# Three of 16 scale-and-offset tiles on VectorE, and half of the transposes of h behind query tile 1, in a hybrid decoder step with expert retrieval

**Trace summary.** One profiled execution on the slowest core, in us unless ns is written; L12 is line 12 of the kernel. 1 busy time (PEld: TensorE's weight loads), 2 busy tenths in 40 slices (PEclk: granted clock), 3 DMA queues, 4 the chain that ended last, 5 costly groups with the idle time before them and its releaser, 6 DMA issues.

```text
span 2665.7 us, 23947 instructions
## 1 busy us (share of the span) xinstructions
PE 2208.9 (83%) x8988; PEld 1294.6 (49%) x8988; DVE 1531.6 (57%) x2407; ACT 198.8 (7%) x376; POOL 893.5 (34%) x828
## 2 busy tenths in 40 slices
PE   8999999987779999798996768777767777687777
PEld 6666667652228888687882223333223333232322
DVE  7799830100027666766677665566665766655655
ACT  0111120210000100001201000000000000000000
POOL 0111111110001443431546445454434444345542
PEclk9999999999999999899998999999999999999999
DMA  5233367879998999998899999999999999999997
GB/s 209 94 127 120 113 263 272 324 310 420 387 379 357 403 422 421 421 422 332 324 374 405 421 422 422 421 418 421 416 422 412 412 417 421 417 421 414 412 422 325
DMA packets 138804, 955.27 MB, mean 358 GB/s; under 512 B 16480, under 2 KB 19296, under 8 KB 30432
## 3 DMA queue, kind: packets, MB, share of 16 engines
q0 software_dynamic: 101376, 725.66, 66.1%
q1 hardware_dynamic: 37344, 228.53, 21.8%
HBM read 946.23 MB, written 6.85 MB: 358 GB/s over the span
## 4 chain that ended last, share of the span: by engine, by line
DMA 44%; PE 24%; DVE 17%; POOL 7%; issue 7%; ACT 1%; SPq 0%; DVEq 0%; POOLq 0%; ACTq 0%
DMA arena<-in_peer_u,arena 30%; DMA arena<-in_peer_v,arena 8%; PE ps L575 7%; PE ps L552 6%; POOL arena L1406 6%; DVE arena L1816 5%; DMA arena<-in_w 5%; PE ps L637 4%; PE ps L786 2%; PE ps L719 1%; DVE arena L1745 1%; POOL arena L1379 1%; DMA arena<-in_cache 1%; DVE arena L1687 1%; PE ps L595 1%
## 5 line engine op out<-in xcount | busy, mean ns | idle before, releaser
L1012 PE MATMUL ps<-arena 128*128 128x512 f32 x1952 | 916.5, 620 | 326.9 <-DVE arena L1830 312.8
L1816 DVE CUSTOM_DVE_ANT_0 arena<-arena 128x2048 f32<-128x2048 f32 x256 | 586.4, 2291 | 454.7 <-DMA arena<-in_peer_u,arena 454.7
L1012 PEld LDWEIGHTS ps<-arena 128*128 128x128 f32 x1952 | 370.8, 197 | 871.7 <-issue 871.3
L552 PE MATMUL ps<-arena 128*128 128x256 f32 (+1 forms) x2560 | 572.8, 385 | 21.6 <-DVE arena L1786 19.4
L552 PEld LDWEIGHTS ps<-arena 128*128 128x128 f32 x2560 | 487.4, 191 | 99.3 <-DVE arena L1786 22.3
L1406 POOL DMA_INDIRECT arena<-in_peer_u,arena x256 | 329.3, 1286 | 601.2 <-DVE arena L1816 553.9
L1406 POOL DMA_INDIRECT arena<-in_peer_v,arena x256 | 298.4, 1166 | 104.5 <-issue 71.3
L575 PE MATMUL ps<-arena 128*128 128x320 f32 x768 | 216.3, 437 | 0.0
L1379 POOL DMA_INDIRECT arena<-in_peer_u,arena x64 | 90.3, 1411 | 353.4 <-DVE arena L1714 190.8
L1759 DVE SCALAR_TENSOR_TENSOR arena<-arena 128x2048 f32<-128x2048 f32 x63 | 148.1, 2351 | 79.4 <-DMA arena<-in_peer_v,arena 75.1
L1745 DVE CUSTOM_DVE_ANT_0 arena<-arena 128x2048 f32<-128x2048 f32 x64 | 146.0, 2291 | 64.9 <-DMA arena<-in_peer_u,arena 64.4
(11 more groups left out here) (256 smaller groups left out, 1399.3 us busy)
## 6 DMA issues: line engine op xcount, KB each, us to landing
arena<-in_w SPq DMA_DIRECT2D x188, 1024.0 KB, 7.8
arena<-in_cache POOLq DMA_DIRECT2D x48, 768.0 KB, 8.1
arena<-in_cache POOLq DMA_DIRECT2D x16, 1024.0 KB, 7.9
arena<-in_w SPq DMA_DIRECT2D x16, 768.0 KB, 8.5
arena<-in_peer_u,arena POOLq DMA_INDIRECT x320, 17.3
arena<-in_peer_v,arena POOLq DMA_INDIRECT x320, 18.5
out_kv<-arena SPq DMA_DIRECT2D x4, 960.0 KB, 11.3
arena<-in_xT SPq DMA_DIRECT2D x4, 640.0 KB, 7.9
```

The source lines that it names most:

```text
L552: ins = pe.matmul(out, lhs(k), rhs(k), start=(k == 0), stop=(k == n - 1))
L1012: ins = pe.matmul(ps[:, b0 + q, :], diag[:, e % DIAGS, :], vb[v][:, q * 512:(q + 1) * 512], start=False, stop=True, skip_group_check=True)
L1816: dve.tensor_tensor_reduce(ub[k], ub[k], htok[n // EXPERTS], 1.0, 0.0, ALU.mult, ALU.add, act_[:, place:place + 1]).then_inc(u_used, 1)
```

**Old kernel.**

| quantity | value |
|---|---|
| median of three runs | 2670.43 us |
| profiled execution: own time, span | 2667.5 us, 2665.7 us |
| busy PE, DVE, ACT, POOL | 2208.9, 1531.6, 198.8, 893.5 us |
| moved by DMA | 955.27 MB, mean 358 GB/s |
| chain that ended last | DMA 44%, PE 24%, DVE 17%, POOL 7%, issue 7%, ACT 1% |
| one dual tensor_scalar of 128x256 on VectorE (L1804) | 0.29 us |

**Computes.**

```python
h = _layer_norm(DEEPNORM_ALPHA * x + mix, ln1_g, ln1_b)   # D_MODEL = 2048
# _peer, for a block of 128 tokens xb of h
q = jnp.dot(xb, w_q)                         # 2048 x 2048
q = q.reshape(PEER_TOKEN_BLOCK, 8, 2, 128)
s1 = jnp.einsum('thd,kd->thk', q[:, :, 0], k1)
s2 = jnp.einsum('thd,kd->thk', q[:, :, 1], k2)
v1, i1 = lax.top_k(s1, 16)
v2, i2 = lax.top_k(s2, 16)
...                                          # the best 16 of the 256 sums give eidx
gate = jax.nn.softmax(top, axis=-1)
ug = u_tab[eidx]                             # rows of 2048 floats
act = jax.nn.gelu(jnp.einsum('td,thkd->thk', xb, ug))
vg = v_tab[eidx]
out = jnp.einsum('thk,thkd->td', gate * act, vg)
```

**Modification.** VectorE applies gain and offset to tiles 13 to 15, with a semaphore of its own, and ScalarE to the first 13. TensorE transposes tiles 0 to 7 ahead of the queries as before, and tiles 8 to 15 behind query tile 1. The loops over four query tiles are written out. Scores of tile k-1 still follow tile k, but scores of tile 1 now come ahead of query tile 2 and not behind it. VectorE waits for the complete token-major h after the first top-k, and SyncE waits for 13 tiles before it loads the sample's second gain and offset.

```diff
+H_DVE = 3
+H_ACT = KT - H_DVE
...
-            sp.wait_ge(h_done, KT)
+            sp.wait_ge(h_done, H_ACT)
             sp.dma_start(g2_a, A["g2_halves"]).then_inc(l2a_in, 16)
...
-            for q in range(4):
-                pe.wait_ge(h_done, 4 * (q + 1))
+            def h_turned(q):
                 for a in range(PT):
                     n = PT * q + a
                     if n >= 4:
                         pe.wait_ge(ht_ready, n - 3)
                     for t in range(4):
                         ins = pe.transpose(ps[:, 4 + n % 4, t * P:(t + 1) * P],
                                            xT[:, 4 * q + t, a * P:(a + 1) * P], ident)
                     ins.then_inc(ht_done, 1)
+            for q in range(2):
+                pe.wait_ge(h_done, 4 * (q + 1))
+                h_turned(q)
+            pe.wait_ge(h_rest, H_DVE)
+            pe.wait_ge(h_done, H_ACT)
...
-            with pe.Fori(0, KT // RING) as i:
-                for k in range(RING):
-                    pe.wait_ge(wsem[k], i * 16 + (16 * (N_OUT // RING) + 16))
-                    pe.wait_ge(qh_ready, i * RING + (k + 1))
-                    matmuls(ps[:, k % 2, 0:SEQ], lambda t: slot(k)[:, t, :], lambda t: xT[:, t, 0:SEQ],
-                            KT).then_inc(used, 1)
-                    if k:
-                        subkey_scores(i, k - 1)
-                subkey_scores(i, RING - 1)
+            def query_tile(k):
+                pe.wait_ge(wsem[k % RING], 16 * ((N_OUT + k) // RING + 1))
+                pe.wait_ge(qh_ready, k + 1)
+                matmuls(ps[:, k % 2, 0:SEQ], lambda t: slot(k % RING)[:, t, :], lambda t: xT[:, t, 0:SEQ],
+                        KT).then_inc(used, 1)
+
+            for k in range(KT):
+                query_tile(k)
+                if k not in (0, 2):
+                    subkey_scores(0, k - 1)
+                if k == 1:
+                    h_turned(2)
+                    h_turned(3)
+                    subkey_scores(0, 1)
+            subkey_scores(0, KT - 1)
...
-            for t in range(KT):
+            for t in range(H_ACT):
                 act.wait_ge(nrm, t // 4 + 1)
                 act.activation(xT[:, t, 0:SEQ], xT[:, t, 0:SEQ], ACT.Identity, bias=ln1[:, 1, t:t + 1],
                                scale=ln1[:, 0, t:t + 1]).then_inc(h_done, 1)
...
+            stage_h(0)
+            stage_h(1)
+            for k in range(KT):
+                p = k % 2
+                act.wait_ge(used, N_OUT + k + 1)
+                act.wait_ge(psc_done, k + 1)
+                act.activation(qh[:, p, :], ps[:, p, 0:SEQ], ACT.Copy).then_inc(qh_ready, 1)
+                act.wait_ge(psc_done, k + 3)
+                act.activation(sx[:, :, k, :],
+                               ps[:, 2 + p, 0:PT * PK].rearrange("p (a k) -> p a k", a=PT), ACT.Copy).then_inc(sx_ready, 1)
+                if k == 1:
+                    stage_h(2)
+                    stage_h(3)
...
                 TT(part, part, spread(rs, 1, 4), ALU.mult)   # .then_inc(nrm, 1), as before
+            dve.wait_ge(nrm, 4)
+            for t in range(H_ACT, KT):
+                TS(xT[:, t, 0:SEQ], xT[:, t, 0:SEQ], ln1[:, 0, t:t + 1], ln1[:, 1, t:t + 1], ALU.mult,
+                   ALU.add).then_inc(h_rest, 1)
...
             dve.wait_ge(sx_ready, 4)
             tile_topk(0)
+            dve.wait_ge(ht_ready, 4 * PT)
             for n in range(LATE):
                 sample_add(EA - LATE + n)
                 dot(n)
```

More of the change, by code:

```diff
@@ L395, in layer_kernel @@
         rv_ready, rs_ready, nrm, h_done = sem("rv"), sem("rsqrt"), sem("normed"), sem("h_feature")
+        h_rest = sem("h_last_features")
         qh_ready, psc_done, sx_ready = sem("query_staged"), sem("subkey_scores"), sem("scores_out")
@@ L1257, in _, with stage_h @@
                                scale=ln1[:, 0, t:t + 1]).then_inc(h_done, 1)
-            for q in range(4):
+            def stage_h(q):
                 for a in range(PT):
@@ L1807, in _ @@
                 part = xT[:, 4 * c:4 * c + 4, 0:SEQ]
-                TT(part, part, spread(rs, 1, 4), ALU.mult).then_inc(nrm, 1)
+                ins = TT(part, part, spread(rs, 1, 4), ALU.mult)
+                ins.then_inc(nrm, 1)
+            dve.wait_ge(nrm, 4)
+            for t in range(H_ACT, KT):
+                TS(xT[:, t, 0:SEQ], xT[:, t, 0:SEQ], ln1[:, 0, t:t + 1], ln1[:, 1, t:t + 1], ALU.mult,
+                   ALU.add).then_inc(h_rest, 1)
             def dot(n):
```

**Estimate beforehand.** Transfers were taken to bound the kernel from about 1315 us; filling most of 5.7 us of lost transfer and about 1 us before it gave 6.2 us: 2670.4 - 6.2 = 2664.2 us, in 2659.5 to 2669.0.

**Effect.** New time over old: 0.9976, so close to no change.

The changed kernel took 2661.39 us (median of 12 runs, 2659.33 to 2666.94) against 2668.98 us for the kernel before, run beside it (median of 12, 2666.61 to 2673.67). The ratio of its time to that of the kernel before is 0.9976, with a 95% interval of 0.9968 to 0.9984: by the medians 7.6 us faster, by the ratio 6.4 us (0.0024 x 2669), interval 4.3 to 8.5 us. A second measurement of the same kernel on another occasion gave 2661.08 us against 2667.77, ratio 0.9978 (0.9967 to 0.9988).

What follows compares the result with a forecast made beforehand.

Steps and rivals of the forecast that it cites:

- The end of the kernel is bound by transfers, and the gain is the idle time of the DMA engines that is filled: From about 1315 us transfers bound the kernel, at 418 GB/s; bytes unchanged, the gain is earlier DMA idle time filled.
- TensorE's earlier start and its saved waits are not what ends last: At the query tiles, TensorE starts about 5.4 us earlier and loses short waits between groups of four, but does not end last.
- Query tiles from 1270.2, scores near 1289: After the layer norm, the first two query tiles begin near 1270.2 instead of 1275.57; scores of head 0 out near 1289.
- the lower clock: At the first query tiles, some of the 5.4 us earlier start is spent at a lower clock; no separate size given.
- How the scores come out near 1289: 13 scaled tiles end near 1270.0, not 1271.5; 3.65 us of transposes leave; 16 turns return behind tile 1, about 2 us.
- The sample adds end 1 us later, so the top-k begins near 1291: On VectorE, three added scale operations of 0.3 us push adds ending at 1290.0 back about 1 us; top-k near 1291.
- The first row near 1302, 7.7 us earlier: After the first top-k, GpSimd issues the first prompt row near 1302 instead of 1309.74, 7.7 us earlier.
- Of 7.7 us of earlier rows 6.2 remain: Earlier rows fill most of 5.7 us transfer lost from 1305 to 1315 and about 1 us before: 6.2 us gained.
- The way to a slower time: the transfers drop again at the second top-k: VectorE's operations delay row gathers 1 us, weights and rows collide, the gap reopens at the second top-k: 2671.5 us, slower 0.04.

**Why the prediction was right, and in what it was not exact.**

The prediction was 2664.2 us, in 2659.5 to 2669.0, for a gain of 6.2 us; the changed kernel took 2661.39 us, 7.6 us less than the kernel before beside it and 6.4 us less by the ratio of the two times, 0.9976 (interval 4.3 to 8.5 us).

The main cause of the outcome is the start of the first top-k. VectorE stood 8.73 us for the scores of head 0, and the top-k began 36.5 us behind the start of the norm's last multiplies, from which times are counted here, as one trace reaches them 1.05 us later than the other; with the change it began at 29.4 (31.0 in a second profile). The prompt's first row went out 7.4 us sooner (5.8 in the second), and the DMA engines moved 364 GB/s instead of 178 in the 10 us in which they had been half idle. With 7.2 us of unused VectorE work ahead of that top-k and everything else as changed, the gain was gone (2669.09 us against 2667.77 for the kernel before beside it, ratio 1.0006, 0.9997 to 1.0015), and with the top-k waiting for one query tile more the kernel was slower than before (2672.72 us against 2668.10, ratio 1.0013, 1.0004 to 1.0022). Point by point:

- *The end of the kernel is bound by transfers, and the gain is the idle time of the DMA engines that is filled.* Right. The bytes moved were 955.27 and 955.34 MB, the rate from 1435 us on 418 and 416 GB/s at a share of 1.01 and 1.00, and in the 180 us from the norm's multiplies the kernel after moved 366 GB/s instead of 352, 2.5 MB more, 6.0 us at that rate.
- *TensorE's earlier start and its saved waits are not what ends last.* Right, and the least obvious step. With the top-k held back by the extra work, TensorE was through with the queries 8.5 us sooner than before the change (132.2 us instead of 140.7 from the norm's multiplies) and nothing of it was left in the time, within the interval. With only the scores of tile 1 moved, and the query stage as late as before (141.1), the kernel still took 2663.41 us against 2668.10 (0.9984, 0.9975 to 0.9993).
- *Query tiles from 1270.2, scores near 1289.* Close: 1271.17 and 1289.85, in an execution whose norm came 1.05 us later. The first two tiles took 16.01 us instead of 14.78; the prediction had set something aside for the lower clock, without a number of its own. In the second profile of the changed kernel the same two tiles took 14.05 us.
- *How the scores come out near 1289.* The time is close, but the working dwells on the shorter scaling and the moved transposes, 5.4 us, and does not name the step that brings more. Before the change the scores of tile 1 stood behind query tile 2, from 1290.18 to 1297.53 us on TensorE, 7.35 us; this order is what the change takes away. With the order alone changed the top-k began at 30.0 us, 6.5 sooner than before, and the kernel was 4.3 us faster by the ratio. With the other parts kept and the old order put back it began only 2.6 us sooner.
- *The sample adds end 1 us later, so the top-k begins near 1291.* This was mis-sized. The last add ended at 1292.8 instead of 1290.0, and the later norm accounts for 1.05 us of that. The three scale operations took 1.06 us, as said; the rest, 0.7 us, is waiting for rows: the eight adds between the norm and the top-k waited 4.73 us in all instead of 3.84, 2.31 of it ahead of the last. In the second profile they waited 6.32 us, and the rest was 2.3 us. The prediction shifted the adds as a block and left out that they are fed by transfers in a stretch in which the DMA share was near 1 (0.99 and 1.02 in the two stretches of 10 us from 1275). The Trainium skill says in "Trainium Kernel Development and Optimization", Key Constraints, that transfers issued from the queues of SyncE, ScalarE and GpSimd run on the same 16 DMA engines and interleave; with the query weights now asked for from 1280.45 instead of 1283.62 us, that fits the late row, but no run took the weights away to show it.
- *The first row near 1302, 7.7 us earlier.* 1303.35 in the trace, 6.4 us earlier, or 7.4 from the norm's multiplies; 5.8 from there in the second profile.
- *Of 7.7 us of earlier rows 6.2 remain.* This term has the right size by the ratio (6.4) and is 1.4 us short by the medians (7.6); the interval holds both. The way it was worked out, 5.7 us of transfer lost from 1305 to 1315 us filled in most part and about 1 us before it, is borne out in kind: between 1305 and 1315 us the change gave 4.4 us (186 GB/s for 10 us, at 418) and in the stretches on both sides, from 1285 to 1305 and from 1315 to 1325, together 1.8 us, while from 1275 to 1285 it lost 1.1 us and from 1365 to 1375, at the second top-k, 1.6 us. So what was left out at one place was made up at another, and that the sum came out so near is in part luck.
- *The way to a slower time: the transfers drop again at the second top-k.* This dip was there before the change and after it; it came earlier and did not shrink (421 to 355 GB/s from 1365 to 1375, 161 and 162 in the ten after), but it cost 1.6 us, less than was gained. VectorE is in the second top-k there and frees no buffer for the next rows of the first table: GpSimd waited 11.04 us for it before the change and 11.05 after. With the 7.2 us of unused work this dip took back nearly all that the earlier query stage had moved forward (1.1 MB more in the first 100 us, 1.0 MB less in the next 80).

What stays open: whether the earlier query stage has a small share. With the scores of tile 1 put back behind tile 2 and the rest of the change kept, the top-k was only 2.6 us earlier than before, for 3.0 us by the medians and 4.3 by the ratio, with an interval of 1.9 to 6.7. The kernel with only those scores moved has the same ratio, 0.9984, with a top-k 3.9 us earlier and queries that end 6.9 us later, which fits a small share as well as noise. The run with 7.2 us of extra work allows at most 0.8 us of it by its ratio's lower end, 0.9997, or 1.4 us with the 0.6 us by which its top-k was later than before; counted from the norm's multiplies, its one profile ended 1.7 us sooner than the one before the change. VectorE's three tiles were worth nothing that could be measured (2662.97 us without them, ratio 0.9983, 0.9973 to 0.9993): by then the top-k waited for the sample adds on VectorE itself, and putting work on that engine frees nothing there.

**What to carry to other kernels.**

When the end of a kernel is bound by transfers, look for stretches where the DMA share drops and ask which instruction first asks for the bytes that are missing there; that instruction's chain is worth its time. A busy engine that merely ends its stage sooner can be worth next to nothing: here 8.5 us of TensorE's were worth 1 to 2 us at the most. What is gained by closing one dip can in part be lost at the next one, so the bytes are best compared over the whole stage. A result that is wanted early should be produced as soon as its inputs are there, even if its producer stalls a little: here moving the small score matmuls of one query tile ahead of the next tile brought 4.3 of the 6.4 us that the whole change did, by the ratios. To find which of two effects of a change pays, delay one of them by its own gain and leave the other, as the 7.2 us of unused work did here.

**What the runs showed of the hardware.**

The same 64 matmuls of the first two query tiles, in the same place of the program, took 14.05 us in one profile and 16.01 in another. Both are profiles of the changed kernel, and TensorE had done the same ahead of them: it stood 7.8 us, transposed the first half for 3.94 us and stood 0.54 us. In three variants with the same order up to there they took 15.99, 16.08 and 14.05 us, and behind a full set of transposes, in the kernel before and in the one with only the scores moved, 14.78 and 14.73. The granted clock goes with the difference: 64 such matmuls at a clock of 1.00, from 1289.65 us in the first profile of the changed kernel, took 13.98 us. In the profile with 16.01 us it is 0.50 until 1274 us, which is 1.2 GHz, and rises in the next two; in the other it is back at 1.00, which is 2.4 GHz, from 1270 us on, with the matmuls begun at 1268.72. First the three stretches of the slower one, then one of the other:

```profile
1270.00:1272.00 2.00, 1.46 (x5) 1.00 (x5) 1.95 (x3) 2.00 (x6) 0.44 (x1) 0.50 0.00 0
1272.00:1274.00 2.00, 2.00 (x6) 1.55 (x6) 1.90 (x2) 0.99 (x3) 2.00 (x1) 0.50 0.85 262
1274.00:1276.00 2.00, 2.00 (x8) 1.64 (x7) 2.00 (x1) 0.00 (x0) 1.70 (x2) 0.72 1.09 336
...
1270.00:1272.00 2.00, 2.00 (x11) 1.77 (x10) 1.90 (x2) 0.53 (x2) 2.00 (x1) 1.00 0.92 348
```

So one profile can mislead by 2.0 us (16.01 against 14.05) about what an earlier start of this stage brings. The last columns of the slower one show another thing: from 1270 to 1272 us nothing was transferred at all. That is the tail of a hole at the norm, 103 GB/s from 1250 to 1262 and 73 from 1262 to 1275 in the kernel after, larger than the one that the change closed, and left as it was.
